# Latent attention: the shared rotated key turned into each head's rows, and two pieces of work reordered

## The edit

Each key head's bank now receives both its 64 plain rows and, by four matmuls with the identity, the 32 shared rotated rows, and one copy takes all 96 rows; the spread is gone. In the attention, the Fourier branch's third and fourth high and low halves are made at step 3 and not at step 1. At the start of the next layer, the third piece of the query weights is split ahead of the fourth tile's sum.

```diff
@@ mla_turn_pe
-            for i in range(2 * MH + 1):
+            for i in range(2 * MH):
...
-                if i == 2 * MH:
+                if i == MH:
                     e.wait_ge(pool.sem, pool.value("k_pe"))
                 for n in range(LT):
...
                     if i < MH:
-                        src, dst = q_rows[:, t, h * MQ:(h + 1) * MQ], PS[0:MQ, bank, cols]
-                    elif i < 2 * MH:
-                        src, dst = z_late[:, t, 512 + h * MN:512 + (h + 1) * MN], PS[0:MN, bank, cols]
+                        last = e.transpose(PS[0:MQ, bank, cols], q_rows[:, t, h * MQ:(h + 1) * MQ], ident)
                     else:
-                        src, dst = k_pe[:, t, :], PS[MN:MQ, bank, cols]
-                    if i < 2 * MH:
-                        last = e.transpose(dst, src, ident)
-                    else:
-                        last = e.matmul(dst, src, ident, start=True, stop=True)
+                        e.transpose(PS[0:MN, bank, cols], z_late[:, t, 512 + h * MN:512 + (h + 1) * MN], ident)
+                        last = e.matmul(PS[MN:MQ, bank, cols], k_pe[:, t, :], ident, start=True, stop=True)
@@ mla_take
-                elif i < 2 * MH:
-                    last = copy(e, mine, kT[0:MN, h, :], PS[0:MN, i % 8, :])
                 else:
-                    last = copy(e, mine, kT[MN:MQ, 0, :], PS[MN:MQ, i % 8, :])
+                    last = copy(e, mine, kT[0:MQ, h, :], PS[0:MQ, i % 8, :])
...
-        def k_pe_spread(e, mine, to):
...
@@ mla_attention_act
-                if i == 1:
+                if i == 3:
                     ye_high_act(e, 2)
                     ye_high_act(e, 3)
@@ late_act
             turned_high_act(e, "o_lat", o_full[0], hT, 3)
+            cuts.to(o_in[0].granules[2])
             o_squares_act(e, 3, 1)
@@ late_dve
             turned_low_dve(e, "o_lat", o_full[0], hT, 3)
+            cuts.to(o_in[0].granules[2])
             o_second_half_dve(e, 3)
             o_sum_dve(e, 3)
-            cuts.to(o_in[0].granules[2])
             o_scale_dve(e, 3)
@@ late_pe
-            for i in range(2 * MH - 7, 2 * MH + 1):
+            for i in range(2 * MH - 8, 2 * MH):
                 e.wait_ge((dve, act)[i % 2].sem, (dve, act)[i % 2].value(f"mla_T{i}"))
-            for tally in (dve, act):
-                e.wait_ge(tally.sem, tally.value("k_pe_spread"))
             mla_attention_pe(e)
```

More of the change, by code:

```diff
@@ L1522, in mla_turn_pe @@
                     if i < MH:
-                        src, dst = q_rows[:, t, h * MQ:(h + 1) * MQ], PS[0:MQ, bank, cols]
-                    elif i < 2 * MH:
-                        src, dst = z_late[:, t, 512 + h * MN:512 + (h + 1) * MN], PS[0:MN, bank, cols]
-                    else:
-                        src, dst = k_pe[:, t, :], PS[MN:MQ, bank, cols]
-                    if i < 2 * MH:
-                        last = e.transpose(dst, src, ident)
-                    else:
-                        last = e.matmul(dst, src, ident, start=True, stop=True)
+                        last = e.transpose(PS[0:MQ, bank, cols], q_rows[:, t, h * MQ:(h + 1) * MQ], ident)
+                    else:
+                        e.transpose(PS[0:MN, bank, cols], z_late[:, t, 512 + h * MN:512 + (h + 1) * MN], ident)
+                        last = e.matmul(PS[MN:MQ, bank, cols], k_pe[:, t, :], ident, start=True, stop=True)
                 last.then_inc(pe.sem, pe.mark(f"mla_heads{i}"))
         def mla_take(e, mine):
-            for i in range(0 if mine is dve else 1, 2 * MH + 1, 2):
+            for i in range(0 if mine is dve else 1, 2 * MH, 2):
                 e.wait_ge(pe.sem, pe.value(f"mla_heads{i}"))
@@ L1539, in mla_take @@
                     last = copy(e, mine, qT[0:MQ, h, :], PS[0:MQ, i % 8, :], MQ ** -0.5)
-                elif i < 2 * MH:
-                    last = copy(e, mine, kT[0:MN, h, :], PS[0:MN, i % 8, :])
                 else:
-                    last = copy(e, mine, kT[MN:MQ, 0, :], PS[MN:MQ, i % 8, :])
+                    last = copy(e, mine, kT[0:MQ, h, :], PS[0:MQ, i % 8, :])
                 last.then_inc(mine.sem, mine.mark(f"mla_T{i}"))
-        def k_pe_spread(e, mine, to):
-            e.wait_ge(dve.sem, dve.value(f"mla_T{2 * MH}"))
-            src = kT[MN:MQ, 0:1, :].broadcast_to([MR, to.stop - to.start, 512])
-            copy(e, mine, kT[MN:MQ, to, :], src).then_inc(mine.sem, mine.mark("k_pe_spread"))
         mla_steps = [(2 * pair + odd, t, 4 if t < NT else 2) for pair in range(MH // 2) for t in range(LT) for odd in range(2)]
@@ L1958, in late_act @@
             mla_take(e, act)
-            k_pe_spread(e, act, slice(1, 4))
             mla_attention_act(e)
@@ L2124, in late_dve @@
             mla_take(e, dve)
-            k_pe_spread(e, dve, slice(4, MH))
             mla_attention_dve(e)
```

## The computation

```python
def mla_kv(kv_a, k_pe, kv_norm, w_kvb, rope):
    b, n = kv_a.shape[:2]
    kv = (rmsnorm(kv_a, kv_norm) @ w_kvb).reshape(b, n, MLA_HEADS, MLA_NOPE + MLA_V)
    k_nope, v = kv[..., :MLA_NOPE], kv[..., MLA_NOPE:]
    k_pe = k_pe[:, :, None, :]
    if rope is not None:
        k_pe = apply_rope_2(k_pe, *rope)
    k = jnp.concatenate([k_nope, jnp.broadcast_to(k_pe, (b, n, MLA_HEADS, MLA_ROPE))], axis=-1)
    return k, v
...
    a_l = blocked_dense_attention(q_l, jnp.concatenate([k_c, k_l], axis=1),
                                  jnp.concatenate([v_c, v_l], axis=1), MLA_SCALE)
    y_l = jnp.concatenate([fourier_mix(f_in) * jax.nn.silu(f_gate),
                           a_l.reshape(b, n, MLA_WIDTH) * jax.nn.silu(m_gate)], axis=-1) @ w_out
```

## Where the time went without the edit

| | |
|---|---|
| time, median of 3 runs | 1147.05 us (1142.06 to 1149.88) |
| profiled execution, its own time | 1141.9 us |
| its span | 1140.1 us |
| PE busy | 1082.1 us (95%) |
| DVE busy | 709.5 us (62%) |
| ACT busy | 576.3 us (51%) |
| chain that ended last | PE 81%, DVE 12%, ACT 3% |
| granted PE clock | 0.99 of full speed |

### Profiler output for the unedited kernel

How to read it: one execution, slowest core, us unless ns; L and a number is a source line. 1 busy time by engine, 2 the same in 40 slices (tenths; PEclk the granted TensorE clock), 3 DMA queues, 4 the chain that set the end, 5 groups by cost and what they waited for, 6 DMA issues and landing times.

```text
span 1140.1 us, 15629 instructions
## 1 busy us (share of the span) xinstructions
PE 1082.1 (95%) x5974; PEld 893.2 (78%) x5974; DVE 709.5 (62%) x1162; ACT 576.3 (51%) x1054; POOL 131.6 (12%) x126
## 2 busy tenths in 40 slices
PE   7997899999999998799999999999998999999997
PEld 6896678888887997577888778889796678789785
DVE  5868756666545758766666536623256653876664
ACT  6644556555435554455555544434235643524772
POOL 1424010000001406001000000001000002022040
PEclk9999999999999999899999999999999999999999
DMA  8753568666665663459756494323211011344000
GB/s 299 238 146 95 188 202 274 185 184 182 186 182 196 227 174 109 154 177 351 234 178 184 138 343 138 86 84 116 74 57 55 1 57 56 129 124 136 1 2 37
DMA packets 109571, 170.45 MB, mean 150 GB/s; under 512 B 7213, under 2 KB 72762, under 8 KB 109242
## 3 DMA queue, kind: packets, MB, share of 16 engines
q1 hardware_dynamic: 107424, 161.92, 45.0%
q0 software_dynamic: 1440, 6.10, 1.5%
q10 hardware_dynamic: 634, 1.44, 0.3%
HBM read 168.39 MB, written 1.05 MB: 149 GB/s over the span
## 4 chain that ended last, share of the span: by engine, by line
PE 81%; DVE 12%; ACT 3%; issue 2%; DMA 1%; SPq 1%; DVEq 0%; POOLq 0%; POOL 0%; ACTq 0%
PE PS L463 16%; PE PS L465 16%; PE PS L464 16%; DVE low L439 5%; PE PS L2900 4%; PE PS L2901 4%; PE PS L2902 4%; PE PS L953 2%; PE PS L1699 1%; PE PS L1806 1%; PE PS L1382 1%; PE PS L1687 1%; PE PS L1644 1%; DVE low L436 1%; DMA ws_rows<-w_s 1%
## 5 line engine op out<-in xcount | busy, mean ns | idle before, releaser
L463 PE MATMUL PS<-high,hT_high 128*128 128x512 f32 (+3 forms) x860 | 329.9, 384 | 14.2 <-DVE low L439 7.8
L464 PE MATMUL PS<-low,hT_high 128*128 128x512 f32 (+3 forms) x860 | 324.2, 377 | 0.0
L465 PE MATMUL PS<-high,hT_low 128*128 128x512 f32 (+3 forms) x860 | 323.9, 377 | 0.0
L439 DVE SCALAR_TENSOR_TENSOR low<-raw,vec_cols,high 128x512 fp32r<-128x512 f32 (+1 forms) x304 | 232.9, 813 | 93.9 <-ACT high L429 93.8
L429 ACT ACTIVATE high<-raw,vec_cols 128x512 fp32r<-128x512 f32 (+1 forms) x304 | 190.1, 675 | 104.8 <-PE PS L465 102.3
L436 DVE TENSOR_TENSOR low<-raw,high 128x1024 fp32r<-128x1024 f32 (+2 forms) x118 | 139.0, 1186 | 162.9 <-ACT high L426 162.3
L426 ACT ACTIVATE high<-raw 128x1024 fp32r<-128x1024 f32 (+2 forms) x122 | 124.4, 1028 | 171.7 <-PE PS L465 92.3
L463 PEld LDWEIGHTS PS<-high,hT_high 128*128 128x128 f32 x860 | 162.0, 188 | 48.4 <-DVE low L439 14.1
L465 PEld LDWEIGHTS PS<-high,hT_low 128*128 128x128 f32 x860 | 161.9, 188 | 25.6
L464 PEld LDWEIGHTS PS<-low,hT_high 128*128 128x128 f32 x860 | 162.1, 188 | 23.6
L2900 PE MATMUL PS<-high,fT_high 128*128 128x512 f32 x176 | 70.4, 400 | 0.0
(11 more groups left out here) (359 smaller groups left out, 1560.7 us busy)
## 6 DMA issues: line engine op xcount, KB each, us to landing
raw<-w_gate_up SPq DMA_DIRECT2D x176, 256.0 KB
raw<-w_in SPq DMA_DIRECT2D x64, 400.0 KB
raw<-w_mod SPq DMA_DIRECT2D x48, 512.0 KB
raw<-w_down SPq DMA_DIRECT2D x44, 512.0 KB
raw<-o_w_in SPq DMA_DIRECT2D x20, 512.0 KB
raw<-w_out SPq DMA_DIRECT2D x16, 512.0 KB
raw<-e_w_in SPq DMA_DIRECT2D x12, 512.0 KB
raw<-e_w_out SPq DMA_DIRECT2D x8, 512.0 KB
```

The costliest lines, as they stand in the source:

```text
L439: last = e.scalar_tensor_tensor(g.low[:, i, :], g.raw[:, i, :], g.gain[:, i:i + 1], g.high[:, i, :].bitcast(F32), ALU.mult, ALU.subtract)
L463: e.matmul(bank, xh[:, k, tokens], g.high[:, i, :], start=first and i == 0, stop=False)
L464: e.matmul(bank, xh[:, k, tokens], g.low[:, i, :], start=False, stop=False)
L465: done = e.matmul(bank, xl[:, k, tokens], g.high[:, i, :], start=False, stop=last and i == len(g.rows) - 1)
```

## Expected

The prediction took TensorE to bound the kernel's last stretches, standing still only where a copy or weight half comes late. Its terms, +5.4 - 0.9 - 2.2 = +2.3 us, led to 1149 us, range 1143.5 to 1155.

## Measured

The kernel now needs 0.7% more time.

The changed kernel takes 1153.04 us in the median of 11 runs (1149.91 to 1157.06), the kernel before 1145.54 us in the median of 11 (1141.84 to 1149.88). The ratio is 1.007, with a 95% interval of 1.0052 to 1.0087: slower by 7.5 us by the medians. That lies in the range of the forecast, but at three times the distance from before, and two of the three terms are off.

The account below looks back on a forecast made before the run.

Parts of the forecast that it names:

- Step 1: Key turn: eight heads with their own four matmuls each take 11.7 us; the next stage begins about 5.4 us later.
- the way to a clearly slower time: Key turn: matmuls between transposes don't overlap, 0.27 us each, adding 9 us; both gains lost; 1161 us; slower chance 0.04.
- Step 2: Attention's start: moved copies let the third weights come about 1.1 us sooner, part returns; gain 0.9 us.
- Step 3: Next layer's start: third query-weight piece's low half made first removes 2.44 us TensorE idle; gain 2.2 us, kept.

## Looking back

### Why the range held and two of the three terms did not

**What made the kernel slower.** The main cause is the key turn. It grew from 7.06 to 18.98 us, 11.92 us on TensorE, which bounds the kernel there; the two reorderings gave back 2.39 and 2.31 us, and the net in the traces is +7.2 us, in the medians +7.5 us. With the old key turn and its spread put back and the reorderings kept, the kernel took 1140.96 us, 0.9954 of before. Inside the key turn, 7.7 us are crossings: the new code goes 32 times from a 64-column transpose to a 32-column matmul and back, and each there-and-back costs 0.24 us. With the same instructions grouped by head, four transposes and then four matmuls, the key turn took 13.22 us. With the matmul widened to 96 columns (and the rotated rows left out of the keys), a pair by turns took 0.328 us and not 0.567.

**Step 1, the key turn costs 5.4 us more: this step failed, in its size.** The prediction counted 0.115 us for a transpose and 0.265 us for a matmul, each as it ran among its like, and 11.7 us for the eight heads. They took 18.1 us. The durations per instruction were sound, even a little high: work without crossings is 0.327 us a pair, 10.5 us. What was missing is that a rate measured in a row of equal instructions need not hold for two kinds by turns. The 7.7 us of crossings are the whole miss of 6.5 us, and more. The prediction had named a cost of matmuls between transposes as the way to a clearly slower time, at 9 us and as a failure to overlap. A cost of that kind came, at 7.7 us, but it goes with a change in how wide a part of the array is used, and the gains that it was to take back stayed.

The Trainium skill bears on this (TensorEngine Tiling (Array Packing), "Key Properties"): it states that changing the tiling mode, and not just the tile, drains TensorE. The traces agree: 0.24 us a round trip from the transposes to 32 columns and back; and with both kinds plain, 64 columns by turns with 32, a pair took 0.70 us, where two such matmuls and that round trip make 0.67. The value matmuls, 64 columns wide and by turns in two halves of the rows, took 0.13 us each (1.02 us for eight) with no such loss. The Trainium skill (TensorEngine Tiling (Array Packing), "Restrictions") lists the fp32 transpose among what column tiling disables. No run here tried a transpose into rows 64 to 95; that the kernel writes them with a plain matmul is in keeping with it.

**Step 2, the attention's start gains 0.9 us: right in direction, with a wait and the clock left out.** The Fourier branch's copies were put two scores later, so that the third weights would come 1.1 us sooner; the third turn started 1.19 us sooner, and the first values waited 0.32 us for the moved copies, as foreseen. Two things were not. VectorE made the moved low halves ahead of the work for the sixth weights, and TensorE waited 0.51 us for those. And the clock: the stretch gained 2.39 us, and most of that is the clock. In the trace of before TensorE had stood still for 1.80 us and had been busy for 1.20 of 3.00 us when its granted clock went to 0.50; the first values and the scores behind them took 3.77 us, where they took 2.11 us at full clock in the changed kernel. With the 1.26 us by which the first values started sooner, and less 0.53 us for the group with the new wait, that makes the 2.39 us. The clock also stayed up in the kernel with the old key turn. With the copies put back at step 1 it fell for 3.4 us and not 6.8, and the changed kernel's gain over that trace was 1.48 us. Between two kernels in which it fell for the same 3.4 us the later copies gained 0.78 us, near the forecast. With the clock up in both, an estimate from these traces leaves no gain: with the copies at step 1 the second values would start 13.65 us after the Fourier branch's turn, by rows at full clock, and with the later ones they started at 13.66 us. How large the gain is on average stays open.

**Step 3, the third piece of the query weights gains 2.2 us: right.** Its low half was made ahead of the fourth tile's sum. The wait of 2.44 us went, a wait of 0.21 us came in front of the context turn, and the stretch became 2.31 us shorter. As foreseen, nothing behind it gave the time back: from the context turn to the end it was 151.53 us before and 151.59 after.

**The sum.** Forecast were +5.4 - 0.9 - 2.2 = +2.3 us; measured +11.9 - 2.4 - 2.3 = +7.2 us. The too small loss and the too small gain partly cancelled, so that 1153.04 us fell in a range of 1143.5 to 1155 about 1149. There is luck in that: from the 1147.05 us that the forecast started from, the measured key turn with the two forecast gains makes 1155.9 us, outside the range.

### What to carry to other kernels

Price a mix of matmul forms by how often it changes the width of the array's part, not only by the sum of its instructions: on TensorE here, 32 round trips between a 64-column transpose and a 32-column matmul cost 7.7 us, and grouping the same instructions by fours got 5.8 us back. Before a small copy is exchanged for work on the engine that bounds the kernel, count that work on that engine: the copy and spread were one wait of 2.38 us, and their replacement was 28 more matmuls. And when one change has parts that act in different stretches, cut both traces at common marks; here the parts that gained (4.7 us together) and the one that lost (11.9 us) could be told apart without a run, and the run with the losing part taken out confirmed them at 0.9954.

### What the runs showed of the hardware that was not expected

- Between fp32 transposes and plain matmuls of 32 columns out to rows 64 to 95, TensorE loses 0.24 us a round trip; the profile shows it as about 0.20 us of "issue" ahead of the next weight load, and as no wait for any engine.
- Going by turns between fp32 transposes and plain fp32 matmuls of 96 columns costs nothing: 0.328 us a pair, against 0.327 us a pair in the grouped kernel with its crossings taken off.
- Plain matmuls of 64 columns that go by turns between the two halves of a bank's rows lose nothing either: 0.13 us each. All the traces fit this reading: a change costs between the whole array (transposes, and plain matmuls of 96 or 128 columns), 64 columns and 32 columns of it.
- A plain matmul of 32 columns isn't cheaper than one of 96: both take about 0.22 us with 128 columns moving, in two instructions.
- In both traces in which TensorE stood still for 1.80 us at the attention's start, the granted clock went to 0.50 at the end of that wait or soon behind it, for 6.8 and 3.4 us. In the five in which that wait was 0.61 us, with 0.50 and 0.32 us behind it, it did so once, for 3.4 us. What the lower clock costs depends on the waits behind it: where it fell in the kernel with the grouped matmuls, the attention took 0.70 us more.
